# Token shift mixed during the samples' attention; RWKV operands and inverses in one program; sample states formed in the outputs' layout

### What does this kernel compute?

```python
prev = concat([shift0[:, None, :], rw[:, :-1]], axis=1)   # token shift; rw is the projection
xs = rw + (prev - rw) * mu                                # 14 tiles of 128 rows
r, k, v, xw, xa, xg = split(xs)
decay = exp(-exp(w_log(xw))); a = sigmoid(a0 + xa @ a2); g = sigmoid(xg) @ g2
kk = normalised(k * k_k); k = k * (1 + (a - 1) * k_a)
# for each token; S is 64 (value) x 64 (key) for each head
sa = einsum('bhvk,bhk->bhv', S, -kk)
S  = S * w + sa[..., None] * (kk * a)[..., None, :] + v[..., None] * k[..., None, :]
y  = einsum('bhvk,bhk->bhv', S, r)
# outputs here: y, the last S of the prompt and of each sample, and the last row of rw
```

### What was edited?

- VectorE mixes the token shift, all but the samples' first tokens, between its copies in the samples' attention; five tiles in each of the first two pairs, four in the third. The last columns are saved there first. The operand program only adds the samples' shift rows.
- The operand program and the inverses are one program. In it the key sums stand behind the low-rank products, the row transposes stand behind the first pairs products, and ScalarE alone copies the rows. The samples' rows of B and K are multiplied by the end decays and stand on two halves of the partitions.
- In the state program VectorE spreads these rows over the samples (eight spreads) and decays the old states (four multiplications) early; TensorE forms each new state with a product of the old state and the identity and one of U and V, already value by key. VectorE and ScalarE copy them out, and four stores of two heads each take the place of eight stores of one sample each.

```diff
 # samples' attention, VectorE
+def mix(c):
+    v.tensor_scalar(shifted[:, 1:SEQ], rwT[:, c, 0:SEQ - 1], V("rwkv_mu", c), None, ALU.mult)
+    dv(v, v.tensor_scalar(shifted[:, SEQ:TOK].rearrange("p (b t) -> p b t", t=DS)[:, :, 1:DS],
+                          rwT[:, c, SEQ:TOK].rearrange("p (b t) -> p b t", t=DS)[:, :, 0:DS - 1], V("rwkv_mu", c), None, ALU.mult))
+    dv(v, v.scalar_tensor_tensor(out=rwT[:, c, :], in0=rwT[:, c, :], scalar=omu[:, c:c + 1], in1=shifted[:, :], op0=ALU.mult, op1=ALU.add))
...
 for e in range(9, 18) if more else []:
     if TAKER[e] == "D":
         take(p + 1, e)
+        mix(5 * p + (e - 10) // 2)
+        if e == 16 and 5 * p + 4 < RT:
+            mix(5 * p + 4)
 # operands, VectorE
-mix(0)
-mix(1)
-v.wait_ge(mixed, 2)
+v.tensor_tensor(rwT[:, :, SEQ:TOK:DS], rwT[:, :, SEQ:TOK:DS], shT[:, :, :], ALU.add).then_inc(mixed, 1)
+v.wait_ge(mixed, 1)
...
-mix(2)
-mix(3)
 v.wait_ge(kk_full, 1)
...
+for n, src in enumerate((bF, kF)):
+    for c in range(4):
+        last = v.tensor_tensor(bks[:, n, c, :]..., src[:, c, SEQ:TOK]..., wends[:, c, :]...to_broadcast([P, NB, DS]), ALU.mult)
...
+v.wait_ge(st_full, NB)
+v.wait_ge(stored.sem, stored.n)
+begin(0)
+begin(1)
+for li in range(5):
...
 # operands and inverses, TensorE
-for i, (lo, r) in enumerate(TILES): ...            # key sums, ahead of the low-rank products
+key_squares()                                      # behind them
...
 for i in range(3):
-    pairs(i, bF, (2 * i, 2 * i + 1)).then_inc(b_full, 1)
+    pairs(i, bF, (2 * i, 2 * i + 1)).then_inc(pairs_full, 1)
+for n in range(5):                                 # row transposes, before in the operand program
+    t.wait_ge(*((k_ready, 4) if n < 4 else (bks_ready, 1)))
...
 # states, TensorE
-t.matmul(out, rowB[0:64, 2, h * RD:(h + 1) * RD], ub[:, h % 2, :, :].rearrange("p b v -> p (b v)"), start=True, stop=False)
-mm = t.matmul(out, rowK[0:64, 2, h * RD:(h + 1) * RD], vb[:, h % 2, :, :].rearrange("p b v -> p (b v)"), start=False, stop=True)
+def new_states(pr):
+    for b in range(NB):
+        for h in (2 * pr, 2 * pr + 1):
+            hs, _, _ = head(h)
+            t.matmul(ps[N_BANK[pr]][hs, b * RD:(b + 1) * RD], S0T[:, b, pr, :], C("ident")[:, hs], start=True, stop=False, tile_position=(0, hs.start))
+            mm = t.matmul(ps[N_BANK[pr]][hs, b * RD:(b + 1) * RD], UV2[:, h * RD:(h + 1) * RD], BKb[:, h, b, :], start=False, stop=True,
+                          tile_position=(0, hs.start))
+    mm.then_inc(n_full, 1)
...
-new_states((0, 1))
+new_states(0)
 step(3)
+new_states(1)
 from_state(3)
-new_states(range(2, RH))
+new_states(2)
+new_states(3)
...
-for n in range(1 + NB):
-    for pr in range(4):
-        mm = t.transpose(ps[OB[n % 4]][0:RD, pr * P:(pr + 1) * P], src, C("ident"))
+for pr in range(4):
+    mm = t.transpose(ps[5][0:RD, pr * P:(pr + 1) * P], ST[:, NCH, pr, :], C("ident"))
 # states, VectorE
+for h in range(4):
+    spread(h)
...
+for pr in range(4):
+    last = v.tensor_tensor(S0T[:, :, pr, :], S0T[:, :, pr, :], wends[:, pr, :]...to_broadcast([P, NB, RD]), ALU.mult)
+last.then_inc(s0_ready, 1)
+for h in range(4, RH):
+    last = spread(h)
+last.then_inc(blk_ready, 1)
 v.wait_ge(q_full, 1)
...
-spread(2) ... spread(7), new_state(0) ... new_state(3)     # between the steps and after them
+new_out(0) ... new_out(2)                                  # copies
 # states, SyncE
+store(sp, O["new_rwkv_sample"][0, :, 2 * pr:2 * pr + 2].rearrange("b h v k -> (h v) b k"), news[:, pr, :, :])
```

More of the change, by code:

```diff
@@ L411, in model @@
             rwT = sbuf(ev, "rwT", [P, RT, TOK])
+            lastc = sbuf(ev, "last_cols", [P, 1 + NB, RT])
+            omu = sbuf(ev, "one_minus_mu", [P, RT])
             with ExitStack() as ml:
@@ L1175, in model @@
                     t1, t2, t3, t4, t5 = (sbuf(st, f"t{n}", [P, 4, TOK])[:, :, :] for n in range(5))
-                    omu = sbuf(st, "one_minus_mu", [P, RT])
                     rn = sbuf(st, "kk_norm", [P, 3, RH])
+                    bks = sbuf(st, "sample_bk", [P, 2, 4, NB * DS])
                     rx = dif[:, :, :].rearrange("p c t -> p (c t)")[:, 0:3 * RDIM].rearrange("p (i h d) -> p i h d", i=3, h=RH)
-                    GROUPS = [range(12, 14), range(4, 8), range(0, 4), range(8, 12)]
@@ L1180, in model @@
                     sh_in, s_in, lo_in = Signal(sem("shift_in")), Signal(sem("state_in")), Signal(sem("lora_in"))
[L1181 to L1184, removed]
+                    (sh_full, lr_full, lr_ready, mixed, st_full, st_free, tg_ready, lo_full, lo_act, sq_ready,
+                     kk_full, kk_var, kk_root, rn_ready, rx_ready, bc_full, kk_ready, ex_in, ex_out, bo_ready, bo_full, b_ready, k_ready, bks_ready, bonus_ready,
+                     v_full, v_taken, row_full, row_act, ar_ready) = (sem(x) for x in (
+                         "shift_turned", "last_turned", "last_rows_ready", "mixed", "state_turned", "state_taken",
@@ L1188, in model @@
+                         "v_turned", "v_taken", "rows_turned", "rows_act", "ar_ready"))
                     kk, rT, kT, vT = t1, rwT[:, 0:4, :], rwT[:, 4:8, :], rwT[:, 8:12, :]
+                    st.close()
+                    BM = sbuf(rk, "BM", [P, 3, RH, 2, RC])
+                    KM = sbuf(rk, "KM", [P, 3, RH, 2, RC])
+                    XT = sbuf(rk, "XT", [P, 3, RH, RC])
+                    inv = rk.enter_context(ExitStack())
+                    X = sbuf(inv, "X", [P, 3, RH, RC])
@@ new lines, in model, with heads @@
+                    T1 = sbuf(inv, "T1", [P, 3, RH, RC])
+                    pairs_full, pairs_ready, keys_full, keys_ready, xt_ready = (sem(x) for x in ("pairs_full", "pairs_ready", "keys_full", "keys_ready", "xt_ready"))
+                    t_full, t_ready, d_full, d_ready = ([sem(f"{x}{i}") for i in range(3)] for x in ("t_full", "t_ready", "d_full", "d_ready"))
+                    LEVELS = [[2, 4, 8, 16, 32], [2, 4, 8, 16, 32], [2, 4]]
+                    BLOCKS = [2, 2, 1]
+                    def heads(bank, r=P):
+                        return ps[bank][0:r, :].rearrange("p (h t) -> p h t", h=RH)
@@ L1189, in model @@
+                    ROWS = [rowB[:, 0, :], rowB[:, 1, :], rowK[:, 0, :], rowK[:, 1, :], rowB[:, 2, :]]
                     with nc.Block() as block:
@@ L1204, in _ @@
                         def _(v):
[L1205 to L1208, removed]
                             v.wait_ge(sh_full, 1)
[L1210 to L1221, removed]
-                            mix(0)
-                            mix(1)
-                            v.wait_ge(mixed, 2)
+                            dv(v, v.tensor_tensor(shT[:, :, :], ps[0][:, 0:RT * NB].rearrange("p (c b) -> p c b", c=RT),
+                                                  V("rwkv_mu", 0, RT).rearrange("p (c o) -> p c o", o=1).to_broadcast([P, RT, NB]), ALU.mult))
+                            v.tensor_tensor(rwT[:, :, SEQ:TOK:DS], rwT[:, :, SEQ:TOK:DS], shT[:, :, :], ALU.add).then_inc(mixed, 1)
+                            v.wait_ge(mixed, 1)
                             for c in range(4):
@@ L1276, in _, with masked @@
                             last.then_inc(bonus_ready, 1)
[L1277 to L1280, removed]
                             v.wait_ge(bonus_ready, 1)
+                            def masked(dst, i, banks, ready):
+                                r = TILES[i][1]
+                                m = C("rw_T" if i < 2 else "sm_T", r).rearrange("p (o a t) -> p o a t", o=1, a=2).to_broadcast([r, 4, 2, RC])
+                                for par in range(2):
+                                    last = v.tensor_tensor(dst[0:r, i, :, :, :].rearrange("p (c e) a t -> p c e a t", e=2)[:, :, par, :, :],
+                                                           ps[banks[par]][0:r, :].rearrange("p (c a t) -> p c a t", c=4, a=2), m, ALU.mult)
+                                last.then_inc(ready, 1)
@@ new lines, in over, with begin @@
+                            def over(name, r):
+                                return C(name, r).rearrange("p (o t) -> p o t", o=1).to_broadcast([r, RH, RC])
+                            def begin(i):
+                                r = TILES[i][1]
+                                v.wait_ge(pairs_full, i + 1)
+                                masked(BM, i, (2 * i, 2 * i + 1), pairs_ready)
+                                v.wait_ge(pairs_ready, i + 1)
+                                dv(v, v.tensor_tensor(XT[0:r, i, :, :], BM[0:r, i, :, 0, :], over("lev1_T", r), ALU.mult))
+                                dv(v, v.tensor_tensor(XT[0:r, i, :, :], XT[0:r, i, :, :], over("ident64", r), ALU.add))
+                                v.transpose(X[0:r, i, :, :].rearrange("p h t -> p (h t)"), XT[0:r, i, :, :].rearrange("p h t -> p (h t)")).then_inc(xt_ready, 1)
@@ new lines, in _ @@
+                            v.wait_ge(st_full, NB)
[3 more added lines that the diff above has]
+                            for li in range(5):
```

(140 more changed lines are left out.)

103 lines of the change are left out of this document (28 added, 75 removed).

### What did one profiled run look like?

One profiled execution on the slowest core, in us unless ns is written; L12 is line 12 of the kernel. 1 busy time (PEld: TensorE's weight loads), 2 busy tenths in 40 slices (PEclk: granted clock), 3 DMA queues, 4 the chain that ended last, 5 costly groups with the idle time before them and its releaser, 6 DMA issues.

```text
span 1888.9 us, 42360 instructions
## 1 busy us (share of the span) xinstructions
PE 1790.3 (95%) x19238; PEld 1148.9 (61%) x19238; DVE 666.3 (35%) x1243; ACT 353.5 (19%) x584; POOL 29.7 (2%) x37
## 2 busy tenths in 40 slices
PE   7989898689799999998999999999999999999997
PEld 6957564587599999996833535344353443535344
DVE  4534332774675554656642110121102111120121
ACT  3223231501243332444310000000000000000002
POOL 0010000000000000000000000000000000000000
PEclk9989998698799999999989999999999999999998
DMA  9130540200654444425499999999999999997994
GB/s 289 45 109 1 150 142 11 37 3 2 181 155 142 150 145 126 155 68 150 143 379 416 417 412 417 397 382 417 364 417 373 405 409 366 417 354 290 399 416 159
DMA packets 166440, 463.28 MB, mean 245 GB/s; under 512 B 27770, under 2 KB 110876, under 8 KB 135412
## 3 DMA queue, kind: packets, MB, share of 16 engines
q1 hardware_dynamic: 164910, 457.37, 65.2%
q0 software_dynamic: 1152, 3.15, 0.4%
q10 hardware_dynamic: 198, 0.05, 0.0%
HBM read 451.57 MB, written 8.95 MB: 244 GB/s over the span
## 4 chain that ended last, share of the span: by engine, by line
PE 52%; DVE 1%; ACT 0%; issue 0%; DVEq 0%; ACTq 0%
PE bank L2623 46%; PE bank L2591 1%; PE bank L310 1%; PE bank L312 1%; PE bank L311 1%; PE bank L2554 0%; PE bank L2475 0%; PE bank L2597 0%; PE bank L2561 0%; PE bank L2490 0%; PE bank L2509 0%; PE bank L2482 0%; ACT ring L2787 0%; DVE mixT L2805 0%; PE bank L2494 0%; PE bank L2686 0%
## 5 line engine op out<-in xcount | busy, mean ns | idle before, releaser
L2623 PE MATMUL bank<-ring,x 128*32 128x512 f32 (+1 forms) x6144 | 587.5, 540 | 0.0
L2623 PEld LDWEIGHTS bank<-ring,x 128*32 128x32 f32 x6144 | 195.0, 110 | 359.9 <-issue 357.2
L2623 PE MATMUL bank<-ring,hid 128*32 128x256 f32 x5376 | 291.5, 379 | 0.0
L2623 PEld LDWEIGHTS bank<-ring,hid 128*32 128x32 f32 x5376 | 174.7, 110 | 117.1 <-issue 3.1
L310 PE MATMUL bank<-x_hi,w_hi 128*128 128x320 f32 (+1 forms) x488 | 151.8, 311 | 0.0
L312 PE MATMUL bank<-x_hi,w_lo 128*128 128x320 f32 (+1 forms) x488 | 150.8, 309 | 0.0
L311 PE MATMUL bank<-x_lo,w_hi 128*128 128x320 f32 (+1 forms) x488 | 150.8, 309 | 0.0
L2129 DVE TENSOR_TENSOR w_lo<-ring,w_hi 128x2048 fp32r<-128x2048 f32 (+2 forms) x51 | 112.5, 2208 | 96.2 <-ACT w_hi L2053 95.9
L2987 DVE TENSOR_TENSOR hrow<-sil,bank 128x512 f32<-128x512 f32 (+1 forms) x48 | 26.9, 616 | 296.1 <-PE bank L2623 296.1
L2950 DVE TENSOR_TENSOR xT<-xT,bank 128x320 f32<-128x320 f32 x56 | 23.5, 483 | 277.4 <-PE bank L2591 277.4
L2053 ACT ACTIVATE w_hi<-ring 128x2048 fp32r<-128x2048 f32 (+2 forms) x51 | 94.1, 1846 | 128.9 <-PE bank L312 124.3
(11 more groups left out here) (569 smaller groups left out, 2209.7 us busy)
## 6 DMA issues: line engine op xcount, KB each, us to landing
ring<-in_moe_w_gu SPq DMA_DIRECT2D x128, 1024.0 KB, 15.9
ring<-in_moe_w_down SPq DMA_DIRECT2D x112, 1024.0 KB, 13.1
ring<-in_moe_w_gu SPq DMA_DIRECT2D x128, 768.0 KB, 10.7
ring<-in_ffn_w_gu_even SPq DMA_DIRECT2D x44, 512.0 KB, 4.9
pages<-in_cache_mla SPq DMA_DIRECT2D x128, 144.0 KB, 2.4
ring<-in_w_in_odd SPq DMA_DIRECT2D x12, 1024.0 KB, 5.6
ring<-in_ffn_w_down_even SPq DMA_DIRECT2D x10, 1024.0 KB, 5.1
proj_ring<-in_w_in_even SPq DMA_DIRECT2D x9, 1024.0 KB, 8.0
```

The lines of the kernel that those rows point to most:

```text
L2623: mm = t.matmul(ps[banks[g3]][SL * y:SL * y + SL, 0:w], act[:, g3, k, :], m_ring[:, slot, at + y * w:at + (y + 1) * w], start=start, stop= ...
```

### What were the times without the change?

| what | value |
|---|---|
| time, median of 3 runs | 1883.43 us (1877.42 to 1886.05) |
| the profiled execution: its own time, its span | 1890.77 us, 1888.9 us |
| mean granted clock of TensorE | 0.962 of full |
| PE busy | 1790.3 us, 95% of the span |
| DVE busy | 666.3 us, 35% |
| ACT busy | 353.5 us, 19% |
| DMA | mean 245 GB/s |

### Did it help?

New time over old: 0.9906, so faster.

The changed kernel took 1869.13 us (median of 5 runs, 1861.25 to 1872.68) against 1886.05 us for the kernel before in the same series (5 runs, 1877.42 to 1889.85): ratio 0.9906, 95% interval 0.9879 to 0.9933, so 17.7 us less, between 12.6 and 22.8. The profiled execution of the changed kernel took 1861.25 us with a span of 1859.4 us, the fastest of the five; the difference between the two profiled spans (29.5 us) is therefore larger than that of the medians and is not what is explained here.

A forecast was written before the change was run, and what follows sets the result against it. The bound was taken to be the chain between VectorE, TensorE and the programs' borders, not DMA or TensorE's peak. 3.3 + 11 - 1 gave about 13 us off 1883.4 us: 1870 us, range 1861 to 1879.

The forecast's parts named there:

- Delays in the samples' attention from the mixing: Samples' attention: fourteen mixes of about 1.1 us fit VectorE's gaps except where two stand together; charged 1 us.
- The scan (a running sum in the operand program) 1.5 us sooner: Operand program: mixing of 14 tiles leaves VectorE, but the scan waits for key sums on TensorE; only 1.5 us gained.
- The first mask, with which the inverses begin, 4 us sooner: Start of the inverses: a program border and two row copies fall away, so the first mask comes about 4 us sooner.
- Part of that taken back ahead of the first inverse level by the row transposes: Inverses: row transposes ahead of the first level take back some of the 4 us, about 0.7 us.
- operands and inverses together: Operand program and inverses: scan, first mask and row transposes taken together save 3.3 us.
- The first state 2 us late: State program: eight VectorE instructions of about 0.68 us in a 3.48 us gap; 2 us late, regained between later steps.
- The next program some 11 us earlier: End of state program: equal 8,192 columns, no vector work between products, four transposes instead of 36; next program 11 us earlier.
- The strongest way to the other side: State program: 128 small products at half clock take 38 us, not some 18; with late mixes 1894 us; slower chance 0.06.
- The sum, 13 us: Whole kernel: 3.3 + 11 - 1, about 13 us off 1883.4 us.
- That a microsecond saved here stays whole: Whole kernel: feed-forward and experts start when this part ends, so a microsecond saved leaves the total almost whole.

### Why the gain came, and where the prediction missed

The kernel became 17.7 us faster (ratio 0.9906, interval 0.9879 to 0.9933), and the main cause is the state program: from the end of the inverses to the next program's first product it took 67.9 us and now takes 50.9 us. With that program alone put back the whole kernel took 1886.04 us against 1886.62 us before the change (ratio 0.9999).

The 17 us are two things. First, the state products end 9.7 us sooner. TensorE used to wait for VectorE's spreads and additions between them and ran at 0.63 of its clock in that stretch; now the spreads are done ahead and it runs at 1.00. With the new products kept and only VectorE's spreads moved back between them (each done twice, so as many as before), the products ended 52.5 us after the inverses instead of 43.7, and the clock fell to 0.50 behind TensorE's waits. So the new form with that work in its way is worth 0.9 us. The form is needed all the same. It lets the spreads be early: it spreads B and K, which are known before the program starts, where the old one spread U, which is computed in it. And its products take TensorE less time: 8.0 us at full clock, where the old sixteen would take 10.3 to 13.8 us, an estimate from starts 0.43 us apart in the trace of the kernel before. Second, from the last product to the next program it now takes 7.2 us instead of 14.5: 36 transposes, with nine copies behind them, became four. With the transposes put back behind the new products the kernel took 1876.63 us and the program 57.0 us, 6.1 us more; the transposes then ran at full clock (32 of them in 3.66 us instead of 5.92 us before).

The Trainium skill (TensorE: Matmul & The Clock Gate, What's actually happening) says that the slow clock is the default and that activity lifts it. The traces agree: the 32 products of a pair of heads took about 2.0 us at a clock of 1.00 in the changed kernel; with the spreads moved back, behind a wait of 2.2 us for VectorE, the second pair's took 3.6 us, mostly at 0.50.

Point by point:

- Delays in the samples' attention from the mixing, charged with 1 us: none. A pair took 34.73 us before and 34.74 us after, and 34.73 or 34.74 us with the mixing taken out of it again.
- The scan (a running sum in the operand program) 1.5 us sooner: it was 3.8 us, of which moving the mixing gave about 2.7 us (with the mixing back alone, the scan came 21.98 us after the attention instead of 19.33). The low-rank products and the key sums took TensorE less time than was read into the old rows: the 24 key products took 2.84 us at their new place against 4.52 us.
- The first mask, with which the inverses begin, 4 us sooner: 3.94 us.
- Part of that taken back ahead of the first inverse level by the row transposes, about 0.7 us: the size and the reason both missed. The inverses took 2.28 us longer, and the transposes were not why. VectorE began the third tile of the matrices to be inverted behind the first tile's multiplication, TensorE stood 3.22 us for it and then ran at 0.53 of its clock. With the third tile begun ahead of the levels and the transposes left where they are, the stretch took 44.2 us instead of 48.3, less than the 46.1 before. So operands and inverses together gave 1.7 us, not 3.3.
- The first state 2 us late, regained when later spreads go: 1.3 us late (25.4 us after the inverses instead of 24.1), and by the second step 1.7 us ahead.
- The next program some 11 us earlier: this is the step that failed most. It was 17 us. The prediction counted columns, found them equal (8,192), and took off the vector work between products and the transposes, but not the clock: the last 16 us of the old products ran at 0.63, the new ones at 1.00. Nor are equal columns equal time: at full clock the new products took 8.0 us, and the old ones would take 10.3 to 13.8 us by the estimate above.
- The strongest way to the other side, small products at half clock for 38 us, 0.3 us each: they took about 8 us in all, 2.0 us for each pair, at full clock. An instruction of such a product lasts 0.22 us from start to end in the trace, but they overlap, so that one of the 128 costs 0.06 us; in the pair at half clock it was 0.11 us (3.6 us for 32).
- The sum, 13 us, came to 18.65 us in the trace and 17.7 us in the times; 1870 us was forecast and 1869.13 us measured, partly because the kernel before took 1886.05 us in the later series and not 1883.43. The misses on the inverses and on the states had opposite signs. That the time came out within 1 us is therefore luck: the terms were off by up to 6 us.
- That a microsecond saved here stays whole: with the state program put back it did, 17 us in the stretch and 16.9 us between the medians, which come from two series and are sure to some us only.

How the 9.7 us divide between TensorE's waits, its clock and the shorter products was not separated by a run of its own; waits and clock went and came back together. That the border between operands and inverses is gone was not tried alone.

### What carries over to other kernels?

Where one engine's short products wait on another's preparation, look for an operand that is known earlier: spreading B and K instead of U let all of it go ahead, and TensorE then kept its clock. Equal columns are not equal time: look at how far apart products of the same form start. Count a wait of TensorE twice where the clock falls behind it, as it did here, once for its length and once for the slower products; small work of VectorE put into gaps of an attention that TensorE bounds cost nothing here. When the result's layout in memory differs from the product's, exchanging the two operands may save the transposes and the copies on the path to the end.

### What was not expected of the hardware?

Short waits of TensorE, three of at most 2.2 us each ahead of the products, were followed by stretches at a granted clock of 0.50 (the kernel with the spreads moved back). And one order of three vector blocks moved the inverses by 4.2 us (48.3 to 44.2), about twice the wait that it shortened (3.22 to 1.09 us).
